# Two matmuls of each weight unit move 336 columns instead of 256

### Which function is being tuned?

```python
def hybrid_layer(x, gain, w_in, f_bias, w_branch, w_out):      # 2 of these
    h = rms_norm(x, gain)
    proj = jnp.einsum('bsd,de->bse', h, w_in)                  # D_IN = 9,808 columns
    ...                                                        # three attentions oa, ob, oc
    y = jnp.einsum('nbsw,nwd->bsnd', jnp.stack([oa, ob, oc], axis=0), w_branch)
    merged = jnp.sum(gates * y, axis=2)
    return x + jnp.einsum('bsd,de->bse', merged, w_out)

def conv_ffn(h, w_up, conv_w, conv_b, w_down):                 # second block, each layer
    a = h @ w_up                                               # 1024 -> 2 * 2816
    gate, val = a[..., :D_FF], a[..., D_FF:]
    ...                                                        # three-tap convolution of gate: g
    return (jax.nn.silu(g) * val) @ w_down

def second_block(x, c, ctx, ...):                              # x and ctx, 256 tokens each
    ...    # layer 0: even_mixer (f, u, v columns), then conv_ffn, for x and ctx
    ...    # layer 1: q, k, v = h @ w_qkv; neighbourhood attention; w_o; conv_ffn, for x alone
```

### Which lines change?

In each weight unit that goes through the three branches below, two of the matmuls move 336 columns instead of 256: the first pass of chunk 0, and the third pass of chunk 1, in the first half of the unit's first bank. The moving operand is read through a flattened view, so the 80 columns more are those that follow in the same tile. Their products fall into the first 80 columns of the bank's other half, where the other half's own first pass, with `start`, writes over them later, or into columns that nobody reads. Units whose first chunks are computed in another order (the first of each layer, `out` 0, `vs`, `eo`, some of `up` and `down`) are left as they were.

```diff
+        LEAD = SEQ + 80
+
+        def flat(t):
+
+            return t.rearrange("p c t -> p (c t)")
...
                                     for c in range(KC):
                                         for n, (a, w) in enumerate(((hl, wh), (hh, wl), (hh, wh))):
-                                            last = nc.tensor.matmul(ov[:, t, :], a[:, c, t * P:t * P + P], w[:, c, :],
+                                            longer = (t, c, n) in ((0, 0, 0), (0, 1, 2))
+                                            to = gb[:, 0:LEAD] if longer else ov[:, t, :]
+                                            by = flat(w)[:, c * SEQ:c * SEQ + LEAD] if longer else w[:, c, :]
+                                            last = nc.tensor.matmul(to, a[:, c, t * P:t * P + P], by,
                                                                     start=c == 0 and n == 0,
                                                                     stop=c == KC - 1 and n == 2)
...
                                     for c in range(kcs):
                                         for n, (w, a) in enumerate(((wl, ah), (wh, al), (wh, ah))):
-                                            last = nc.tensor.matmul(ov[:, m, :], w[:, c, m0:m0 + P], a[:, a0 + c, :],
+                                            longer = (j, m, c, n) in ((0, 0, 0, 0), (0, 0, 1, 2))
+                                            a1 = (a0 + c) * SEQ
+                                            to = gb[:, 0:LEAD] if longer else ov[:, m, :]
+                                            by = flat(a)[:, a1:a1 + LEAD] if longer else a[:, a0 + c, :]
+                                            last = nc.tensor.matmul(to, w[:, c, m0:m0 + P], by,
                                                                     start=c == 0 and n == 0,
                                                                     stop=c == kcs - 1 and n == 2)
...
                                     for n, (a, w) in enumerate(((h2_lo, wh), (h2_hi, wl), (h2_hi, wh))):
-                                        last = nc.tensor.matmul(gb[:, tt * 256:tt * 256 + 256], a[:, c, t0:t0 + P],
-                                                                w[:, c, :], start=c == 0 and n == 0,
-                                                                stop=c == KC - 1 and n == 2)
+                                        wide_ = LEAD if (j, tt, c, n) in ((0, 0, 0, 0), (0, 0, 1, 2)) else 256
+                                        last = nc.tensor.matmul(gb[:, tt * 256:tt * 256 + wide_], a[:, c, t0:t0 + P],
+                                                                flat(w)[:, c * 256:c * 256 + wide_],
+                                                                start=c == 0 and n == 0, stop=c == KC - 1 and n == 2)
...
                                     for n, (w, a) in enumerate(((wl, ah), (wh, al), (wh, ah))):
-                                        last = nc.tensor.matmul(to, w[:, c, m0:m0 + P],
-                                                                a[:, c, s_ * SEQ:s_ * SEQ + SEQ],
+                                        first = (kind in ("u", "f") or kind in ("up0", "down0", "down1")) and (j, m, s_) == (0, 0, 0)
+                                        wide_ = LEAD if first and (c, n) in ((0, 0), (1, 2)) else SEQ
+                                        t1 = (m + s_) * SEQ
+                                        last = nc.tensor.matmul(gb[:, t1:t1 + wide_], w[:, c, m0:m0 + P],
+                                                                a[:, c, s_ * SEQ:s_ * SEQ + wide_],
                                                                 start=c == 0 and n == 0,
                                                                 stop=c == kcs - 1 and n == 2)
```

### Where does the old version spend its time?

One profiled execution on the slowest core, in us unless ns is written; L12 is line 12 of the kernel. 1 busy time (PEld: TensorE's weight loads), 2 busy tenths in 40 slices (PEclk: granted clock), 3 DMA queues, 4 the chain that ended last, 5 costly groups with the idle time before them and its releaser, 6 DMA issues.

```text
span 1639.3 us, 32127 instructions
## 1 busy us (share of the span) xinstructions
PE 1594.8 (97%) x13979; PEld 1508.8 (92%) x13979; DVE 952.7 (58%) x1200; ACT 759.2 (46%) x1147; POOL 126.4 (8%) x101
## 2 busy tenths in 40 slices
PE   6999999999999999999999999999999999989999
PEld 6998999989988999889899999999999996889999
DVE  5888566477885665545247443344346336667664
ACT  5555555455455554454245322232226436755453
POOL 0320000003220000000010000000002101100000
PEclk9999999999999999989999999999999999989999
DMA  8766666776766666712123323333226424245764
GB/s 265 232 231 206 217 197 216 246 240 227 235 228 203 203 216 236 275 61 95 52 64 100 96 80 89 112 95 96 72 57 203 113 78 104 59 148 162 219 183 132
DMA packets 330621, 259.91 MB, mean 159 GB/s; under 512 B 24049, under 2 KB 323057, under 8 KB 330482
## 3 DMA queue, kind: packets, MB, share of 16 engines
q1 hardware_dynamic: 312546, 252.47, 48.1%
q10 hardware_dynamic: 17936, 5.40, 1.6%
HBM read 256.80 MB, written 1.05 MB: 157 GB/s over the span
## 4 chain that ended last, share of the span: by engine, by line
PE 84%; DVE 9%; ACT 4%; issue 1%; DMA 1%; DVEq 0%; ACTq 0%; SPq 0%; POOL 0%
PE banks_g L1333 35%; PE banks_g L897 20%; PE banks_g L1067 5%; PE banks_g L887 4%; PE banks_g L1318 3%; PE banks_g L920 2%; DVE w_lo L2098 2%; PE banks_g L1207 2%; PE bank_s L1015 1%; DVE w_lo L2377 1%; PE bank_t L1028 1%; ACT w_hi L1511 1%; PE bank_o L1042 1%; ACT w_hi L1707 1%; PE bank_t L1380 1%
## 5 line engine op out<-in xcount | busy, mean ns | idle before, releaser
L1333 PE MATMUL banks_g<-h_hi,w_lo 128*128 128x256 f32 x1296 | 363.3, 280 | 2.2 <-DVE h_lo L2568 1.3
L1333 PE MATMUL banks_g<-h_lo,w_hi 128*128 128x256 f32 x1296 | 361.4, 279 | 0.0
L1333 PE MATMUL banks_g<-h_hi,w_hi 128*128 128x256 f32 x1296 | 361.4, 279 | 0.0
L2377 DVE TENSOR_TENSOR w_lo<-raw,w_hi 128x2048 fp32r<-128x2048 f32 (+1 forms) x100 | 208.1, 2081 | 101.9 <-ACT w_hi L1707 101.7
L2098 DVE TENSOR_TENSOR w_lo<-raw,w_hi 128x2048 fp32r<-128x2048 f32 x92 | 211.7, 2301 | 78.9 <-ACT w_hi L1511 78.3
L1333 PEld LDWEIGHTS banks_g<-h_hi,w_lo 128*128 128x128 f32 x1296 | 243.5, 188 | 4.6 <-DVE h_lo L2568 2.1
L1333 PEld LDWEIGHTS banks_g<-h_lo,w_hi 128*128 128x128 f32 x1296 | 246.1, 190 | 0.1
L1333 PEld LDWEIGHTS banks_g<-h_hi,w_hi 128*128 128x128 f32 x1296 | 243.3, 188 | 0.0
L897 PE MATMUL banks_g<-h_hi,w_lo 128*128 128x256 f32 x800 | 226.6, 283 | 0.0
L897 PE MATMUL banks_g<-h_hi,w_hi 128*128 128x256 f32 x800 | 222.3, 278 | 0.0
L897 PE MATMUL banks_g<-h_lo,w_hi 128*128 128x256 f32 x800 | 222.2, 278 | 0.0
(11 more groups left out here) (384 smaller groups left out, 3278.0 us busy)
## 6 DMA issues: line engine op xcount, KB each, us to landing
raw<-w_in SPq DMA_DIRECT2D x76, 1024.0 KB, 4.8
ada_raw<-ada_w SPq DMA_DIRECT2D x48, 1024.0 KB, 7.3
raw<-w_up SPq DMA_DIRECT2D x88, 512.0 KB, 4.6
raw<-w_down SPq DMA_DIRECT2D x32, 704.0 KB, 4.4
raw<-w_branch SPq DMA_DIRECT2D x12, 1024.0 KB, 5.0
raw<-qkv SPq DMA_DIRECT2D x12, 1024.0 KB, 4.9
raw<-w_out SPq DMA_DIRECT2D x8, 1024.0 KB, 5.0
raw<-even_in SPq DMA_DIRECT2D x6, 1024.0 KB, 4.8
```

What stands on the lines that cost most here:

```text
L1333: last = nc.tensor.matmul(to, w[:, c, m0:m0 + P], a[:, c, s_ * SEQ:s_ * SEQ + SEQ], start=c == 0 and n == 0, stop=c == kcs - 1 and n == 2)
L2377: nc.vector.tensor_tensor(w_lo[:, u % SLOTS, 0:n], raw[:, u % SLOTS, 0:n], w_hi[:, u % SLOTS, 0:n].bitcast(F32), ALU.subtract).then_inc(dv ...
```

### What were the times without the change?

| | |
|---|---|
| median of 2 runs | 1634.19 us (1633.95 to 1634.42) |
| profiled execution: its own time | 1641.18 us |
| profiled execution: span | 1639.3 us |
| mean granted TensorE clock | 0.991 of full speed |
| PE busy | 1594.8 us (97%), 13979 matmuls |
| PEld (weight loads) busy | 1508.8 us (92%) |
| DVE / ACT / POOL busy | 952.7 / 759.2 / 126.4 us |
| DMA | 259.91 MB, mean 159 GB/s |

### What did the forecast say?

The prediction took TensorE's matmuls as the limit where the change acts: 20, 27 and 15 us won make 62, less 10 is 52 us; counting on most of it, it forecast 1,588 us, range 1,560 to 1,645 us.

### Faster or slower?

The edit cost 0.57% of the run time.

With the change the kernel took 1645.86 us (median of 43 runs, 1643.32 to 1649.16), beside 1639.03 us for the kernel before (median of 42 runs, 1625.33 to 1648.15). The ratio is 1.0057, with a 95% interval of 1.0043 to 1.0072: slower by about 9 us (the means are 1636.3 and 1645.7 us). The times of before spread over 23 us from execution to execution, those of after over 6 us.

A forecast was written before the change was run, and what follows sets the result against it.

The forecast's parts named there:

- bound by TensorE's stream of matmuls: Layers' and second block's unit loops: the chain of waits runs mostly through TensorE matmuls, 20% and 35% of the span.
- The cost: All 288 longer matmuls, layers and second block: 80 columns at 0.44 ns are 35 ns each, 10 us in all.
- the pay-back: Unit matmuls, layers and second block: some 33 ns of lead for the following load brings a faster step, winning 62 us.
- where the prediction had 27: First feed-forward of the second block: some 2,700 matmuls going from 118 to 108 ns would win 27 us.
- the 20 put down for them: Layers: 3,840 matmuls, coming every 113 ns, would win 20 us at 108 ns.
- The two paces were seen: The same matmul comes every 113 ns in a layer, 118 ns in the first feed-forward; load and matmul keep a step.
- the direction: Unit matmuls: a longer matmul can move load and matmul into a faster step, 108 ns.
- The slow pace of the first feed-forward: Second block's first feed-forward: 118 ns a matmul (5.30 us for 45), lasting through hundreds of matmuls.
- The way to the other side that the prediction named: Unit matmuls: weight load sets the pitch, no lead survives, cost up to 10 us, 1,643 us; no separate chance given.

### Why was the prediction wrong?

The main cause first. The kernel became slower by about 9 us because the layers became longer by 10 us, while the second block, by subtraction, neither won nor lost much on the average of executions. With the longer matmuls in the layers alone, the layers ended at 714.3 us of the span, as with the whole change (714.2), where the kernel before has 703.9; with them in the second block alone they ended at 703.6, and the kernel took 1633.85 us, 12.0 less than with the whole change. Counted matmul by matmul the layers took 10.8 us more: 6.9 are the 184 longer matmuls themselves, 6.6 come from 1,446 more matmuls at the slow pace, 0.6 from other matmuls, and 3.3 us went off again because waits between units were shorter. A second profile of the kernel before had its layers end at 703.6 us too, so this difference is not one between two executions.

- That the kernel is bound by TensorE's stream of matmuls where the change acts was right: the chain of waits kept its lines and shares, and no wait was added.
- The cost was right. The prediction took 35 ns for 80 columns and 10 us for 288 matmuls; they measured 37 ns and 10.6 us, and the first matmul behind other work paid as much as one in a running stretch.
- The step that failed is the pay-back: that a longer matmul gives the next weight load a lead and brings the pace down to 108 ns, worth 62 us. No lasting pace of this matmul below 113.3 ns appeared in any run. It has two paces, 113.3 and 117.8 ns, at full granted clock in both, and a longer matmul can switch from one to the other. So the best that a switch can win is 4.4 ns a matmul: 12 us in the first feed-forward's 2,712 matmuls (319.41 us slow, 307.36 quick), where the prediction had 27. The layers were mostly quick before (3,040 of 4,406 matmuls at one of the two paces), and the 1,366 slow ones had 6 us to win, not the 20 put down for them. The last feed-forward was quick in the profile that was read, and had nothing to win.
- The two paces were seen, and that a pace lasts was right: one longer matmul, alone in the whole kernel, turned the first feed-forward from 113.3 to 117.8 ns, and it stayed so to the stretch's end, 319.44 us. But the direction was taken for granted. That matmul made the pace worse. The prediction had no reason why the faster pace should be the one that follows; it depends on the pace at entry. With one longer matmul in each unit of the layers, all 8 that came at the quick pace of a running stretch left the slow one, and 6 of the 8 that came at the slow pace left the quick one. Behind other work, where the kernel before had 24 of 74 units slow ten matmuls later, 44 were slow with the one longer matmul and 54 with the two.
- The slow pace of the first feed-forward was taken for a property of that stage. It was one outcome: the same program, run again, took 307.36 us there instead of 319.41, with the last feed-forward slow instead. The change made that stretch quick in each profile that has its pairs of longer matmuls (310.95 us with its own 2.1 us of columns; 310.56 with the second block's alone), because there the two of a unit undo each other: in 30 of its 32 units the first switched from quick to slow and the second back. That wins 8.5 us where the stretch would have been slow and loses 3.6 where it would have been quick. The times of after spread over 6 us and those of before over 23, which agrees with a stretch that is quick every time.
- The way to the other side that the prediction named, the added columns at full cost and no lead, came closest in time (1,643 us forecast, 1,646 measured), but partly by luck: it had neither the slower pace in the layers nor the quicker one in the second block, which by the averages nearly cancel.

What stays open is what the two paces are inside the engine. Weight loads start 2 to 5 ns after the matmul ahead of them at both, so the trace doesn't tell them apart by that. With 16 more columns instead of 80 in the same matmuls the layers ended 1.8 us later, and the kernel took 1634.36 us. The trace shows what differs: all 12 second longer matmuls that came at the quick pace there left it quick, where with 80 columns all 4 left the slow one. Why is not shown.

### What carries over to other kernels?

Compare the pace of equal matmuls across several profiles of the same program before calling it the pace of a stage: one of two possible paces, seen in one profile, looks like a property of the code. Where a change is meant to kick a pipeline into a better step, find the better step in a trace first, take the difference between the two seen paces as the bound of the gain, and ask in which step each stage is entered. Count the kick's own cost in full, and make it as small as it still works: in this kernel pairs with 16 columns held the feed-forward quick as those with 80 did (309.48 and 310.95 us), for about a fifth of the cost of the columns.

### What did the runs show of the hardware?

- A matmul of 256 moving columns with its own weight load of 128 columns, fp32r, at the full granted clock (2.4 GHz), had two lasting paces: 113.33 ns (272 cycles) and 117.78 ns (three in 353.3 ns). Each held for some 2,850 matmuls in a row, across unit and bank changes. Which one a long stretch takes changes between executions of one program: one stretch took 319.41 us in one profile and 307.36 in another, and by an estimate from the 4.4 ns a matmul the other, of some 1,490 matmuls, moves the kernel by 6.6 us.
- The Trainium skill's page "TensorE: Matmul & The Clock Gate", section "Back-to-back issue gap", gives 262 cycles for 256 columns with a warm clock as the isolated gap, by estimate 109 ns at 2.4 GHz, and says that in a stream of loads and matmuls the spacing is set by both. In these traces of such a stream the quickest lasting pace was 113.3 ns, so the isolated gap was not reached; no run here takes the load away, so its share in the spacing is not shown.
- One matmul of 336 columns in a running stream switched the pace in both directions: from 113 to 118 ns (it then took 148 ns to the next start) and from 118 to 113 (153 ns). Alone in its unit it did the first in all 9 cases (8 in the layers, one in the first feed-forward) and the second in 6 of 8. With 272 columns the pace was quick again within some eight matmuls in all 12 cases in which the second of a pair came at the quick one.
